# The first three score tiles of the attention placed inside the projection's last column group

## The edit

- The scores of the first pair's tiles 7, 6 and 5 are issued by TensorE in the projection, behind units (5,5), (5,6) and (5,8).
- The bias passes of tiles 7 and 6 are issued by VectorE behind its own turn of units (5,5) and (5,6), their exponentials by ScalarE behind units (5,6) and (5,7). Both write into a part of the tensor `h` that the raw weights have left. The heads stage begins with the transposes of tile 7; it does the third tile's bias pass and exponential itself.
- The score tile (4 of the 8 PSUM banks) is allocated ahead of the projection; the projection's own small PSUM tiles `tp` and `fp` become views of it and of one more bank. `least`, `total` and three semaphores are shared by both stages.
- GpSimd's clearing of `qm` moves from the start of the heads stage into the projection, and the semaphore `ready` goes away.
- The store of the projection's last unit is issued at the start of the heads stage.

The diff without the lines that only rename `fp`:

```diff
@@ -49,6 +49,7 @@
+OPEN = (7, 6, 5)
@@ -163,6 +164,21 @@
     sp.dma_start(dst[:, :, 0:HD * nh], src).then_inc(loaded, 16)
+
+
+def causal_scores(pe, c, score, qT, kT, q):
+
+    two = range(2)
+    for e in two:
+        pe.matmul(score[:, e, P * q:P * q + P], c["identb"][:, :], c["causal"][:, :], start=True, stop=False,
+                  skip_group_check=True)
+    for lo in range(0, P * (q + 1), 512):
+        hi = min(lo + 512, P * (q + 1))
+        for e in two:
+            rows = slice(HD * e, HD * e + HD)
+            mm = pe.matmul(score[:, e, lo:hi], qT[rows, P * q:P * q + P], kT[rows, lo:hi], start=not lo <= P * q < hi, stop=True,
+                           skip_group_check=True)
+    return mm
 
@@ -214,8 +230,10 @@
         zp = ps("zp", [P, 3, W])
-        tp = ps("tp", [P, 2, W])
-        fp = ps("fp", [P, 3, W])
+        score, first_prob = early["score"], early["first_prob"]
+        tp = score[:, 0, :].rearrange("p (u n) -> p u n", u=2)
+        f_last = ps("f_last", [P, W])
+        fp = [score[:, 1, 0:W], score[:, 1, W:2 * W], f_last[:, :]]
 
@@ -269,6 +287,7 @@
         unit = lambda g, n: NT * g + n
+        OPENING = {unit(5, 5): (0, OPEN[0]), unit(5, 6): (1, OPEN[1]), unit(5, 8): (2, OPEN[2])}
         units = [(g, n) for g in range(NGRP) for n in range(NT)]
@@ -375,7 +394,7 @@
                         store_turned(U - 2)
-                    if stores(U):
+                    if stores(U) and U + 1 < NU:
                         store_rows(U)
@@ -399,6 +418,9 @@
                     .then_inc(bias_ready, 1)
+                pool.wait_ge(group_done, unit(5, 0))
+                for qm in early["qm"]:
+                    pool.memset(qm, 0.0)
 
@@ -430,24 +452,30 @@
                         turn(U - 2)
+                    if U in OPENING:
+                        i, q = OPENING[U]
+                        if i == 0:
+                            pe.wait_ge(early["qk_loaded"], 16 * 2)
+                        wait(pe, early["biased"], 2 * i)
+                        causal_scores(pe, c, score, early["qT"], early["kT"], q).then_inc(early["scored"], 1)
...
@@ -526,6 +554,14 @@
                         act.activation(f_split[:, :, 0:HA], f_raw[:, :, :], ACT.Copy).then_inc(f_upper, 1)
+                    if U in (unit(5, 6), unit(5, 7)):
+                        i = n - 6
+                        w = P * (OPEN[i] + 1)
+                        for e in two:
+                            act.wait_ge(early["biased"], 2 * i + e + 1)
+                            act.activation(first_prob[i][:, e, 0:w], first_prob[i][:, e, 0:w], ACT.Exp,
+                                           bias=early["least"][:, i, e:e + 1], scale=-1.0,
+                                           accum_out=early["total"][:, i, e:e + 1]).then_inc(early["expd"], 1)
                     if g > 0 and g + 1 < NGRP and n == 0:
@@ -653,6 +689,18 @@
                         dve.tensor_scalar(cp[:, 1, :], cp[:, 0, :], -1.0, None, ALU.mult).then_inc(sums_ready, 1)
+                    if U in (unit(5, 5), unit(5, 6)):
+                        i, q = OPENING[U]
+                        w = P * (q + 1)
+                        if i == 0:
+                            dve.wait_ge(early["bias_loaded"], 16 * 4)
+                            dve.wait_ge(w_lower, KD * NGRP)
+                        dve.wait_ge(early["scored"], i + 1)
+                        for e in two:
+                            dve.tensor_tensor_reduce(out=first_prob[i][:, e, 0:w], in0=score[:, e, 0:w],
+                                                     in1=early["bias"][:, e, 0:w], scale=-1.0, scalar=-NEG, op0=ALU.add,
+                                                     op1=ALU.min, accum_out=early["least"][:, i, e:e + 1])\
+                               .then_inc(early["biased"], 1)
                     if U == unit(2, 4):
@@ -734,13 +782,12 @@
         oT = spare(0, 2).rearrange("p (u n) -> p u n", u=2)
-        least = sb("least", [P, 4, 2])
-        total = sb("total", [P, 4, 2])
+        least, total = early["least"], early["total"]
         share = sb("share", [P, 4, 2])
...
         second_half = spare(3, 1).rearrange("p (e d) -> p e d", e=2)
-        score = ps("score", [P, 2, SEQ])
+        score = early["score"]
         tp = ps("turn", [P, 2, 512])
@@ -781,7 +828,8 @@
 
-        ready = sem("ready")
+        assert tuple(q[0] for _, q in units[0:3]) == OPEN
+        weights_of = lambda U, e: early["first_prob"][U][:, e, :] if U < 2 else prob[:, U % RING, e, :]
         qk_loaded = [early["qk_loaded"], sem("qk_loaded1")]
@@ -790,13 +838,11 @@
         mix_loaded = sem("mix_loaded")
-        scored = sem("scored")
-        biased = sem("biased")
+        scored, biased, expd = early["scored"], early["biased"], early["expd"]
         opened = sem("opened")
...
         weighed = sem("weighed")
-        expd = sem("expd")
         turned = sem("turned")
@@ -870,7 +916,9 @@
 
-                sp.wait_ge(ready, 1)
+                last = NT * 6 - 1
+                sp.dma_start(a["v_all"][SEQ:TOK, 512:D], early["z"][:, 512 * (last % 4):512 * (last % 4) + 512])\
+                  .then_inc(early["z_stored"][last % 4], 16)
                 for g in range(len(pairs)):
@@ -889,8 +937,6 @@
             def _(pool):
-                pool.memset(qm[0], 0.0)
-                pool.memset(qm[1], 0.0).then_inc(ready, 1)
                 for g, (h0, nh) in enumerate(pairs):
@@ -965,7 +1011,7 @@
                                 pe.wait_ge(weighed, stuck[U] + e + 1)
-                            mm = pe.transpose(tp[:, G % 2, P * x:P * x + P], prob[:, U % RING, e, P * b:P * b + P], ident[:, :])
+                            mm = pe.transpose(tp[:, G % 2, P * x:P * x + P], weights_of(U, e)[:, P * b:P * b + P], ident[:, :])
                         mm.then_inc(turned, 1)
@@ -994,11 +1040,8 @@
 
-                pe.wait_ge(ready, 1)
-                scores(0)
-                scores(1)
                 for x in range(NU + 2):
-                    if x + 2 < NU:
+                    if 0 < x and x + 2 < NU:
                         scores(x + 2)
@@ -1046,9 +1089,6 @@
 
-                for U in two:
-                    for e in parts(U):
-                        start(U, e)
                 for x in range(NU + 1):
@@ -1154,9 +1194,6 @@
 
-                for U in two:
-                    for e in parts(U):
-                        add_bias(U, e)
                 for x in range(NU + 2):
@@ -2068,6 +2105,11 @@
                            for lo in (2 * (TOK + PAST), 2 * (TOK + PAST) + 2 * P)]
+            early |= {n: sem(n) for n in ("scored", "biased", "expd")}
+            early |= {n: both.enter_context(nc.sbuf_tensor(n, [P, 4, 2], F32)) for n in ("least", "total")}
+            early["first_prob"] = [h[:, 2 * i:2 * i + 2, :] for i in range(2)]
+            attention = ExitStack()
+            early["score"] = attention.enter_context(nc.psum_tensor("score", [P, 2, SEQ], F32))
             released = projection(nc, c, a, dram, h, early)
@@ -2081,6 +2123,7 @@
             heads(nc, c, a, dram, merged, released, early, late, mixw)
+            attention.close()
             x_stored = [sem(f"x_rows_stored{u}") for u in range(2)]
```

More of the change, by code:

```diff
@@ L437, in _ @@
                                 for xs in (x_low, x_high):
-                                    mm = pe.matmul(fp[0:2 * HA, i, 0:w], f_split[:, k, :], xs[:, k, lo:lo + w],
+                                    mm = pe.matmul(fp[i][0:2 * HA, 0:w], f_split[:, k, :], xs[:, k, lo:lo + w],
                                                    start=(k == 0 and xs is x_low), stop=(k == KD - 1 and xs is x_high))
@@ L443, in _ @@
                         for m in range(NT):
-                            mm = pe.transpose(fp[:, 0, 2 * HA * m:2 * HA * m + 2 * HA], fT[:, P * m:P * m + P],
+                            mm = pe.transpose(fp[0][:, 2 * HA * m:2 * HA * m + 2 * HA], fT[:, P * m:P * m + P],
                                               c["ident"][0:2 * HA, 0:2 * HA])
@@ L449, in _ @@
                         for m in range(NT):
-                            mm = pe.transpose(fp[0:HA, m // 4, P * (m % 4):P * (m % 4) + P], logf[:, m, :], c["ident"][:, :])
+                            mm = pe.transpose(fp[m // 4][0:HA, P * (m % 4):P * (m % 4) + P], logf[:, m, :], c["ident"][:, :])
                         mm.then_inc(lf_turned, 1)
@@ L629, in _ @@
                         for i, (lo, w) in enumerate(((0, W), (W, W), (2 * W, P))):
-                            ins = dve.tensor_copy(fT[:, lo:lo + w], fp[0:2 * HA, i, 0:w])
+                            ins = dve.tensor_copy(fT[:, lo:lo + w], fp[i][0:2 * HA, 0:w])
                         ins.then_inc(f_copied, 1)
@@ L633, in _ @@
                         dve.wait_ge(f_turned, 1)
-                        both = fp[:, 0, 0:2 * HA * NT].rearrange("p (n i h) -> p n i h", n=NT, i=2)
+                        both = fp[0][:, 0:2 * HA * NT].rearrange("p (n i h) -> p n i h", n=NT, i=2)
```

(2 more changed lines are left out.)

## The computation

```python
def project_heads(xn, w_in, b_f, g_qa, g_ka, g_qb, g_kb):
    b, t, _ = xn.shape
    z = xn @ w_in
    q, k, v = (z[..., j * D_MIX:(j + 1) * D_MIX].reshape(b, t, N_HEADS, HEAD_DIM) for j in range(3))
...
def forgetting_attention(q, k, v, cq, ck, q_pos, k_pos):
    s = jnp.einsum('bqhd,bkhd->bhqk', q, k).astype(jnp.float32) * ATTN_SCALE
    s = s + jnp.swapaxes(cq, 1, 2)[..., :, None] - jnp.swapaxes(ck, 1, 2)[..., None, :]
    s = jnp.where(k_pos[None, :] <= q_pos[:, None], s, NEG_INF)
    p = jax.nn.softmax(s, axis=-1)
    return jnp.einsum('bhqk,bkhd->bqhd', p.astype(v.dtype), v)
```

## The kernel as it stood

| what | us |
|---|---|
| time, median of 3 (lowest to highest) | 1347.08 (1345.42 to 1349.84) |
| the profiled execution's own time | 1347.01 |
| its span in the profile | 1345.4 |
| TensorE busy (share of the span) | 1221.9 (91%) |
| VectorE busy | 609.1 (45%) |
| ScalarE busy | 508.5 (38%) |
| GpSimd busy | 116.5 (9%) |
| mean granted clock of TensorE | 0.962 |

### Profiler output for the unedited kernel

One profiled execution on the slowest core, in us unless ns is written; L12 is line 12 of the kernel. 1 busy time (PEld: TensorE's weight loads), 2 busy tenths in 40 slices (PEclk: granted clock), 3 DMA queues, 4 the chain that ended last, 5 costly groups with the idle time before them and its releaser, 6 DMA issues. The chain is left out here.

```text
span 1345.4 us, 19687 instructions
## 1 busy us (share of the span) xinstructions
PE 1221.9 (91%) x7464; PEld 963.4 (72%) x7464; DVE 609.1 (45%) x1096; ACT 508.5 (38%) x1078; POOL 116.5 (9%) x196
## 2 busy tenths in 40 slices
PE   6999999999789999988878999359999999989997
PEld 5878888888455656655556888259999999957776
DVE  5734763210354555587855433633333333323443
ACT  5623232221355566666754432413222222213321
POOL 2000000000000000000015000022111111012110
PEclk9999999999899999998998999569999999999999
DMA  8623454314727466533369961258878788733331
GB/s 292 198 63 111 135 147 124 112 60 138 242 70 231 152 216 190 182 116 128 77 239 226 254 211 60 78 145 272 280 259 254 261 269 271 248 109 105 109 110 47
DMA packets 100399, 228.41 MB, mean 170 GB/s; under 512 B 23017, under 2 KB 50676, under 8 KB 94175
## 3 DMA queue, kind: packets, MB, share of 16 engines
q1 hardware_dynamic: 77631, 161.26, 35.8%
q0 software_dynamic: 16160, 53.50, 13.9%
q10 hardware_dynamic: 6528, 12.58, 3.6%
HBM read 171.55 MB, written 57.71 MB: 170 GB/s over the span
## 5 line engine op out<-in xcount | busy, mean ns | idle before, releaser
L1708 PE MATMUL moe_gu<-moe_xT,moe_room 128*128 128x208 f32 x1024 | 190.5, 345 | 0.6 <-ACT moe_xT L1810 0.6
L1708 PEld LDWEIGHTS moe_gu<-moe_xT,moe_room 128*128 128x128 f32 x1024 | 184.0, 194 | 2.7 <-ACT moe_xT L1810 0.9
L416 PE MATMUL zp<-w_low,x_high 128*128 128x512 f32 x432 | 175.2, 406 | 11.0 <-DVE w_low L550 8.6
L416 PE MATMUL zp<-w_high,x_low 128*128 128x512 f32 x432 | 171.6, 397 | 0.0
L416 PE MATMUL zp<-w_high,x_high 128*128 128x512 f32 x432 | 171.5, 397 | 0.0
L968 PE MATMUL heads_turn<-ident,heads_prob 128*128 128x128 f32 x626 | 93.8, 284 | 24.2 <-ACT heads_probT L1040 23.6
L493 ACT ACTIVATE z<-zp,ssx 128x512 f32<-128x512 f32 x54 | 37.2, 688 | 203.7 <-PE zp L416 203.7
L416 PEld LDWEIGHTS zp<-w_low,x_high 128*128 128x128 f32 x432 | 81.8, 189 | 30.5 <-DVE x_low L545 11.6
L1040 ACT ACTIVATE heads_probT<-heads_turn 128x512 f32<-128x512 f32 (+2 forms) x136 | 71.7, 544 | 81.2 <-PE heads_turn L968 81.0
L968 PEld LDWEIGHTS heads_turn<-ident,heads_prob 128*128 128x128 f32 x626 | 71.6, 144 | 37.8 <-ACT heads_probT L1040 34.0
L1908 DVE COPY moe_y<-moe_yp 104x512 f32<-104x512 f32 x64 | 44.3, 692 | 116.2 <-PE moe_yp L1720 116.2
(11 more groups left out here) (298 smaller groups left out, 2094.2 us busy)
## 6 DMA issues: line engine op xcount, KB each, us to landing
moe_room<-in_w_gu SPq DMA_DIRECT2D x16, 2048.0 KB, 10.0
moe_room<-in_w_ed POOLq DMA_DIRECT2D x16, 1024.0 KB, 11.0
scratch_grouped<-z POOLq DMA_DIRECT2D x32, 416.0 KB, 25.1
scratch_grouped<-moe_y SPq DMA_DIRECT2D x16, 832.0 KB
h<-in_w_in ACTq DMA_DIRECT2D x24, 512.0 KB, 4.8
scratch_qkT<-ring SPq DMA_DIRECT2D x36, 256.0 KB, 2.6
heads_ckT<-in_cache_kT SPq DMA_DIRECT2D x9, 1024.0 KB, 5.2
heads_cv<-in_cache_v SPq DMA_DIRECT2D x9, 1024.0 KB, 5.0
```

The source lines that it names most:

```text
L416: mm = pe.matmul(zp[:, U % 3, :], xs[:, k, n * P:n * P + P], ws[g % 2][:, k, :], start=(k == 0 and i == 0), stop=(k == KD - 1 and i == 2))
L1708: mm = pe.matmul(gu[:, u, side, BS * f:BS * f + BS], wgu[u][:, k, DE * side + P * f:DE * side + P * f + P], xT[u][:, k, :], start=(k == 0 ...
```

## Measured

Faster: a run takes 0.83% less time than it did.

The changed kernel took 1336.69 us (median of 4, 1335.19 to 1336.98) beside 1347.62 us (median of 4, 1345.42 to 1349.84) for the kernel before: a ratio of 0.9917, with a 95% interval of 0.9902 to 0.9932, so 9 to 13 us faster. The profiled execution took 1336.78 us, its span is 1335.2 us and its mean granted clock 0.965.

The account below looks back on a forecast made before the run. TensorE was taken to bound the kernel up to the seam and wait behind it; 5.8 + 0.7 = 6.5 us replace 16.1, gaining 9.6, less half a microsecond for loads: 1338.0 us, 8 times in 10 between 1334.5 and 1342.0.

Parts of the forecast that it names:

- the 9.1 that the forecast took off: At the seam between projection and heads stage: a gain of 9.6 us, less half a microsecond for later loads.
- the hand-over: Between projection and heads stage: 0.7 us remains, from the last store's issue at 343.96 to GpSimd's start at 344.63.
- the first transposes: Behind the seam: start 6.5 us behind the last projection matmul in place of 16.1, with the order from there as before.
- the loads: In the attention: loads of the next heads now have less time, so half a microsecond is taken off the gain.
- the whole 16.1 us: At the seam before the change: from the last projection matmul to the first transpose of the attention's probabilities, 16.1 us.
- Each of the three score tiles waited for the bias pass of the tile ahead: At the seam before the change: three tiles' scores each wait for a bias pass in the same PSUM tile, within 16.1 us.
- The matmuls are all that the projection pays: In the projection: three score tiles add at most 2.4, 2.1 and 1.8 us, about 5.8 together; idle VectorE and ScalarE take the rest.
- The first transposes start 9.6 us earlier behind the last projection matmul: At the seam: 5.8 + 0.7 = 6.5 us in place of 16.1, a gain of 9.6 us.
- From there the order is as before: From the first transposes on: order unchanged, the third tile's bias pass beside them as before; no further gain counted.
- The way to end slower: In the projection: half-height score matmuls halve the clock for the last three tiles, some 17 us more, about 1354; slower given 0.03.

## Looking back

### Why the prediction was right

Forecast were 1338.0 us, a gain of 9 us, with a range of 1334.5 to 1342.0; measured were 1336.69 us, a gain of 11 us. Direction and range held. Against the seam, where the traces show 10.8 us, the 9.1 that the forecast took off were 1.7 too few, and the sizes of three terms account for it: the hand-over (0.4 too much), the first transposes (0.9 left out) and the loads (0.5 taken off for nothing).

The main cause: before the change the attention opened with three tiles of scores, and TensorE waited ahead of each with nothing else to do: 2.4 us for the hand-over and GpSimd's clearing ahead of the first, 2.5 and 2.2 us for the bias pass of the tile ahead in front of the second and third. From ScalarE's last copy in the projection to the fourth tile's scores it took 19.63 us. With the three tiles' scores and two of their bias passes and exponentials inside the projection this stretch takes 4.58 us and the projection 4.26 us more, 10.79 us less in all. Of this, 6.8 us are waits of TensorE that went away (7.1 us before, 0.3 after), which the traces show; 4.0 us are the low clock that followed the waits: with dummy transposes in the same waits, and the real work left where it was, the granted clock was 1.00 throughout, that stretch became 3.95 us shorter and the kernel 0.30% faster (0.14 to 0.45%). The shorter hand-over does not explain the gain: alone on the kernel before it took 1344.68 us beside 1345.33, no gain that the timing resolves. With only the first of the three tiles in the projection the kernel took 1339.82 us beside the same 1345.33.

How large the parts are in a typical execution is less sure. The differences between traces are all larger than those between medians: 10.8 and 8.6 us for the whole change, 3.95 and 3.0 for the filled waits, 1.95 and 0.65 for the hand-over alone. The profiled execution of the kernel before was 1.7 us above its median of 24, which fits, but no run shows that this excess lay at the seam.

Step by step, with what the prediction held in bold:

- **Each of the three score tiles waited for the bias pass of the tile ahead.** True of two. The first waited 2.4 us for the hand-over and GpSimd's clearing; the sum is not touched, as it starts from the whole 16.1 us.
- **The matmuls are all that the projection pays.** Put at 5.8 us for three tiles. Measured 4.26 for two and 1.62 for the third (347.94 to 349.56 us), 5.9 together. Right. VectorE's and ScalarE's added work delayed nothing: TensorE is busy 26.66 of 26.66 us in that stretch.
- **The hand-over between the stages remains at 0.7 us.** Measured 0.33 between the last score matmul and the first transpose. Too high by 0.4: the third tile's scores run while ScalarE makes the last copy, so the other engines are nearly done when TensorE is. Where TensorE ended with the projection matmuls themselves and GpSimd's clearing and the last store were out of the way, the idle was 1.1 us.
- **The first transposes start 9.6 us earlier behind the last projection matmul.** Measured 16.09 us before (342.83 to 358.92) and 1.95 now (347.94 to 349.89), with 4.26 us added ahead of it: 9.9 us.
- **From there the order is as before.** The order is, the speed is not, and this is the step that was mis-sized most. The prediction named the low clock at the seam, but priced it only where the work left; the stage of the first transposes, which stayed, had run at 0.57 of the clock and took 3.63 us. With TensorE's idle gone it runs at 1.00 and takes 2.73: 0.9 us more of gain.
- **Half a microsecond off for later loads.** Not seen. The fourth tile's scores start 9.93 us earlier than before (362.55 and 352.62), the first pair's sample scores 9.9 (383.9 and 374.0), and the span is 10.2 shorter.
- **The way to end slower: narrow matmuls break the stream and the clock falls, some 17 us more, about 1354 us.** It did not: the granted clock is 1.00 from 321.38 us to the fourth tile's scores. By the forecast's own sum, 1338 + 17, it would have been 1355.

The 0.6 us between 10.8 at the seam and 10.2 in the span have no cause in the change that a run showed. The projection's last copy, less the moved tiles, starts at 342.92 us before and 343.78 after, but at 344.47 with only the hand-over changed and 344.66 with the waits filled: among these executions, one of each kernel, it floats by 1.7 us.

On the clock, the Trainium skill, page "TensorE: Matmul & The Clock Gate", section "What's actually happening", says that the array's clock is gated to half or full by how busy the engine has been of late. The windows of this case agree: fully idle waits of 2.2 to 2.5 us were followed, in the next stretch of work or the one after it, by a mean of 0.50 to 0.65, and the same waits half filled by 1.00.

### What to carry to other kernels

Where one stage ends with one engine saturated and the next begins with a chain between engines over a single buffer, put the chain's first links into the saturated stage: its dominant engine pays only its own instructions, here 5.9 us and a hand-over of 0.3 for what took 16.1 us at the seam. Price the low clock as well as the waits, and also for work that is not moved but comes just behind; a run with dummy matmuls in the waits, everything else untouched, measures the clock's share by itself. Shortening one idle gap of several may buy little, because the clock can then fall after the next one: here, in one trace of each, the shorter hand-over alone gained 1.3 us of idle, 1.4 us of the first tile's scores and 0.5 of the second's, and gave 1.3 back in the third's.

### What the runs showed of the hardware

- Useless work made the kernel faster: 22 transposes of the identity in waits, 0.30% less time (0.14 to 0.45%).
- The clock's fall came late in some places and early in others for nearly the same pattern of waits. Before, after 2.4 us of idle, the first tile's scores had 0.57 and the third's 0.92; with the hand-over cut to 1.1 us of idle the first tile had 1.00, the second 0.65 and the third 0.50. In one stretch of idle the record shows 1.00 and the low clock only when work comes (348.90 to 351.40 us of the kernel before), in another 0.50 (353.10 to 355.30 us with the hand-over cut).
- A mean such as 0.57 is a mixture of the two levels. In half-microsecond windows of the kernel before, the clock is 0.50 from 345.0 to 348.0 us, 1.00 from 348.5 to 351.5 and 0.50 from 352.0 to 355.0: it rose while TensorE was still busy with the first tile's scores, which end at 348.94 us, and stayed up through the wait behind them.
- The full-height projection matmuls behind the half-height score matmuls keep their pace: behind the first tile's scores they start every 0.23 us (329.20, 329.43, 329.66), as ahead of them, and the tile of 1024 keys lengthens the step from one copy of ScalarE to the next from 5.60 to 7.84 us, and the one of 896 keys adds 2.02.
